# Three weight items in the opening of the feed-forwards, and the squares of two norms summed on TensorE

## The diff under test

Two things. In `ffn` the opening takes a third item, the gate item of hidden tile 1, at every x tile, into the first bank of the second pair; the loop behind it begins with the up item of that hidden tile. And in the feed-forwards of the second stack (`apart=True` in place of `adds=True`) the second pass of the squares is no longer added up by GpSimd with two products at the end: TensorE multiplies each of the eight tiles of squares with ones, one behind each x tile of the opening.

```diff
     def sums_after(self, pe):
-        self.sums(pe, self.passes - 1)
+        if not self.apart:
+            self.sums(pe, self.passes - 1)
+    def sum_after(self, pe, j):
+        if self.apart:
+            k, at = self.k, self.b_sq + (self.passes - 1) * KT
+            pe.wait_ge(k.sq_done.s, at + j + 1)
+            mm = pe.matmul(k.ps[:, 7, 0:T], k.ones[:, :], k.h[:, j, :], start=(j == 0), stop=(j == KT - 1))
+            if j == KT - 1:
+                mm.then_inc(k.sum_done.s, 1)
...
             for j in range(KT):
                 prep.here(pe, j)
-                for half in range(2):
-                    mm = product_both(pe, k.ps[:, gates[0][half], :], w.tile(half * ITEM + j), k.hp.tile(j),
+                for part in range(3):
+                    mm = product_both(pe, k.ps[:, gates[part // 2][part % 2], :], w.tile(part * ITEM + j), k.hp.tile(j),
                                       start=(j == 0), stop=(j == KT - 1))
                     if j == KT - 1:
                         mm.then_inc(k.item_used, 1)
+                prep.sum_after(pe, j)
             prep.x_read(pe)
             prep.sums_after(pe)
             for b in range(1, FT):
-                for half in range(2):
+                for half in range(1 if b == 1 else 0, 2):
...
     def second_ffn(layer, gates, following, into):
-        prep = Prep(k, ..., Prep.POST, ..., adds=True)
+        prep = Prep(k, ..., Prep.POST, ..., apart=True)
```

More of the change, by code:

```diff
@@ L269, with __init__ @@
     POST = 2
-    def __init__(self, k, gain_col, pending=0, post_col=None, cuts=True, adds=False, early=0, source=None):
+    def __init__(self, k, gain_col, pending=0, post_col=None, cuts=True, adds=False, early=0, source=None, apart=False):
         self.k, self.gain_col, self.pending, self.post_col = k, gain_col, pending, post_col
-        self.early, self.source = early, source
+        self.early, self.source, self.apart = early, source, apart
         self.ready, self.result, self.late, self.cuts, self.tail = k.x_ready, k.result, k.late, cuts, None
@@ L4144, in second_ffn @@
     def second_ffn(layer, gates, following, into):
-        prep = Prep(k, VEC_AT["norm_ffn_pre_2"] + KT * layer, Prep.POST, VEC_AT["norm_mix_post_2"] + KT * layer, adds=True)
+        prep = Prep(k, VEC_AT["norm_ffn_pre_2"] + KT * layer, Prep.POST, VEC_AT["norm_mix_post_2"] + KT * layer, apart=True)
         return ffn(k, prep, gates, following, into)
```

## What the kernel has to compute

```python
def first_block(x, ...):                       # 4 layers
    for i in range(DEPTH):
        h = rms_norm(x, norm_mix_g[i])
        ...                                    # mix: fourier, s5, attention, fourier
        x = x + mix.astype(x.dtype)
        h = rms_norm(x, norm_ffn_g[i])
        x = x + swiglu(h, ffn_w_gate_up[i], ffn_w_down[i]).astype(x.dtype)

def second_block(x, ...):                      # 2 layers
    for layer in range(DEPTH_2):
        h = rms_norm_2(x, norm_mix_pre[layer])
        ...                                    # m: hybrid, gated delta net
        x = x + rms_norm_2(m, norm_mix_post[layer])
        h = rms_norm_2(x, norm_ffn_pre[layer])
        x = x + rms_norm_2(swiglu_2(h, ffn_w_gate[layer], ffn_w_up[layer], ffn_w_down[layer]),
                         norm_ffn_post[layer])

def swiglu_2(h, w_gate, w_up, w_down):
    return (jax.nn.silu(h @ w_gate) * (h @ w_up)) @ w_down
```

## Baseline

| | |
|---|---|
| time, median of 3 (lowest to highest) | 2390.8 us (2383.34 to 2392.9) |
| profiled execution, its own time / its span | 2375.55 us / 2373.7 us |
| mean granted TensorE clock | 0.971 |
| TensorE matmuls (PE), busy | 2221.8 us, 94% |
| VectorE (DVE), busy | 1620.5 us, 68% |
| ScalarE (ACT), busy | 1302.2 us, 55% |
| GpSimd (POOL), busy | 932.1 us, 39% |
| chain that ended last, by engine | PE 76%, DVE 9%, POOL 6%, issue 5%, ACT 3% |

### Its profile

The page is one execution under the profiler, slowest core; times in us unless marked ns, Lnnn a source line. Parts: engine busy times, 40 slices in busy tenths (PEclk is TensorE's granted clock), DMA queues, the critical chain, the costliest instruction groups (busy, mean ns, idle before and its releaser), DMA issues.

```text
span 2373.7 us, 45911 instructions
## 1 busy us (share of the span) xinstructions
PE 2221.8 (94%) x17790; PEld 2022.3 (85%) x17790; DVE 1620.5 (68%) x2822; ACT 1302.2 (55%) x2272; POOL 932.1 (39%) x798
## 2 busy tenths in 40 slices
PE   7999877999999999899999999999998899998997
PEld 7999766988888998788888899788888888987886
DVE  3779897588631776687578756838867656546874
ACT  4543665466444666665456556646644455545662
POOL 1311598022168555421012147752214445455211
PEclk9999899999999999999999999999999889999999
DMA  5675300455636544355445554334563222223552
GB/s 189 206 206 186 100 2 1 142 186 187 202 133 185 162 135 133 126 190 194 147 146 191 197 174 151 131 116 151 188 199 122 75 88 84 89 87 127 188 198 94
DMA packets 103723, 344.59 MB, mean 145 GB/s; under 512 B 16176, under 2 KB 22000, under 8 KB 103136
## 3 DMA queue, kind: packets, MB, share of 16 engines
q1 hardware_dynamic: 102432, 339.16, 43.1%
q0 software_dynamic: 1088, 2.61, 0.5%
HBM read 340.56 MB, written 1.16 MB: 144 GB/s over the span
## 4 chain that ended last, share of the span: by engine, by line
PE 76%; DVE 9%; POOL 6%; issue 5%; ACT 3%; ACTq 0%; POOLq 0%; DVEq 0%
PE ps L177 23%; PE ps L176 11%; PE ps L164 10%; PE ps L165 10%; PE ps L166 10%; PE ps L174 2%; POOL s_parts L1518 2%; POOL lo L141 1%; PE ps L175 1%; POOL s_parts L1523 1%; POOL s_parts L1524 1%; DVE ps L2096 1%; ACT hi L102 1%; PE ps L1802 1%; DVE h_parts L373 1%
## 5 line engine op out<-in xcount | busy, mean ns | idle before, releaser
L102 ACT ACTIVATE hi<-raw 128x1024 fp32r<-128x1024 f32 x623 | 651.0, 1053 | 304.9 <-PE ps L177 151.8
L124 DVE TENSOR_TENSOR lo<-raw,hi 128x1024 fp32r<-128x1024 f32 x421 | 511.7, 1222 | 155.0 <-ACT hi L102 154.4
L141 POOL TENSOR_TENSOR lo<-raw,hi 128x512 fp32r<-128x512 f32 x384 | 496.1, 1319 | 283.2 <-ACT hi L102 282.9
L177 PE MATMUL ps<-h_parts,hi 128*128 128x512 f32 x1540 | 553.8, 398 | 0.0
L164 PE MATMUL ps<-h_parts,hi 128*128 128x256 f32 x1624 | 484.8, 299 | 29.8 <-POOL lo L141 9.9
L165 PE MATMUL ps<-h_parts,hi 128*128 128x256 f32 x1624 | 467.9, 288 | 0.0
L166 PE MATMUL ps<-h_parts,lo 128*128 128x256 f32 x1624 | 467.7, 288 | 0.0
L176 PE MATMUL ps<-h_parts,lo 128*128 128x256 f32 x1540 | 434.2, 282 | 3.5 <-DVE h_parts L373 3.5
L164 PEld LDWEIGHTS ps<-h_parts,hi 128*128 128x128 f32 x1624 | 320.0, 197 | 38.7 <-issue 14.2
L177 PEld LDWEIGHTS ps<-h_parts,hi 128*128 128x128 f32 x1540 | 291.7, 189 | 59.8
L165 PEld LDWEIGHTS ps<-h_parts,hi 128*128 128x128 f32 x1624 | 320.5, 197 | 0.6
(11 more groups left out here) (548 smaller groups left out, 4031.9 us busy)
## 6 DMA issues: line engine op xcount, KB each, us to landing
raw<-in_weights SPq DMA_DIRECT2D x623, 512.0 KB, 3.3
at_bias<-bias_group SPq DMA_DIRECT2D x64, 64.0 KB, 2.7
consts<-in_consts SPq DMA_DIRECT2D x1, 1314.5 KB, 10.5
s_cT<-in_s_b SPq DMA_DIRECT2D x1, 1024.0 KB, 7.8
s_cw<-in_s_c SPq DMA_DIRECT2D x1, 1024.0 KB, 9.9
s_parts<-in_s_bn SPq DMA_DIRECT2D x4, 256.0 KB, 9.4
s_cT<-s_rows POOLq DMA_DIRECT2D x16, 64.0 KB, 9.7
at_bias<-bias_groups SPq DMA_DIRECT2D x16, 64.0 KB, 2.7
```

Of the source, the lines that this page charges most:

```text
L102: act.activation(k.hi[:, item % CUT, :], k.raw[:, item % RAW, :], ACT.Copy).then_inc(k.item_rounded, 1)
L124: engine.tensor_tensor(k.lo[:, item % CUT, :], k.raw[:, item % RAW, :], k.hi[:, item % CUT, :].bitcast(F32), ALU.subtract)\
L141: ins = pool.tensor_tensor(k.lo[:, item % CUT, at], k.raw[:, item % RAW, at], k.hi[:, item % CUT, at].bitcast(F32), ALU.subtract)
L177: return pe.matmul(out, wh, both, start=False, stop=stop, **more)
```

## Timing with the edit

Change in run time: +0.62%.

The changed kernel takes 2401.7 us (median of 6 runs, 2395.7 to 2407.9) against 2388.9 us before (median of 6): ratio 1.0062, 95% interval 1.0039 to 1.0086, so it is slower, by 13 us between the medians. The profiled execution has a span of 2393.8 us, 20.1 us more than the one of before, at a mean granted clock of 0.966 against 0.971.

The account below looks back on a forecast made before the run. TensorE was taken to bound `ffn`'s steady loop, with the fifth item hanging on the norm's chain. 2390.8 us plus 15 us (8.4 first stack, 6.6 second) plus 4 us of clock gave 2410 us, range 2396 to 2419 us.

Parts of the forecast that it names:

- The mechanism: In `ffn`, the fifth weight item waits on the norm's 6.2 us chain; moving an item ahead starts it about 2.8 us later.
- Delay in the first stack: In three feed-forward openings, the third item delays the fifth item by about 2.8 us each, 8.4 us.
- Delay in the second stack: In two openings, the third item and six more products, less waits, cost about 3.3 us each, 6.6 us.
- the case against: Without GpSimd's adds x comes faster, waits hide item and products; kernel ends near 2386 us; no separate chance given.
- The clock: Pause before the fifth item may drop granted clock to 0.50: 1.5 us per feed-forward, 7.5 us, counted as 4 us.
- the base: The time of the kernel before, 2390.8 us, to which the forecast added its terms.

## Looking back

### Why the prediction was right

The forecast was 2410 us, slower, within 2396 to 2419 us; 2401.7 us were measured, slower by 13 us (ratio 1.0062). The mechanism was right. Of the three terms of the sum, the first stack's and the clock's were too large, and the second stack's came out near though its parts do not add up as they were summed.

**The main cause.** Each feed-forward begins with an opening (x tile by x tile), then the sum of squares, and from there a chain over root, reciprocal, scaling and silu to the cut of the fifth weight item, 6.2 us before and after the change. TensorE needs that item before it can go on. The change put one weight item more ahead of the sums, so the chain starts later, and left one item instead of two to cover it: TensorE's idle time in front of the fifth item went from 0.78 to 3.5 us, in five feed-forwards from 3.9 to 17.8 us. It is the order, not the amount of work: moving the sums behind the third item in the kernel before, with nothing else changed, gave the same 17.8 us of idle time and 2404 us, where the kernel before took 2388 us beside it. And it is that one dependency: cutting the fifth item ahead of the chain brought the changed kernel from 2402 to 2389 us and its idle time there from 17.8 to 9.1 us, in short pauses after which the clock did not fall.

**Delay in the first stack, 8.4 us forecast.** It was said that the third item makes each opening 2.8 us longer, since TensorE is busy in nearly all of it. Measured to the fifth item: 2.7, 1.0 and 1.8 us, 5.5 us in all. The mechanism held, the size only in the first opening, the one that was read: the row that showed TensorE busy throughout was taken at a granted clock of 0.50, and this opening ran at 0.79 before and 0.84 after. In the third both ran at 1.00. There the opening, with its two products with ones, took 7.3 us before and 9.1 us after. Two items are 5.9 us of work at 2.94 us each, so that with two TensorE had about 1 us to give, waiting for x (the low parts of its eight tiles take VectorE 5.7 us), though the profile shows it busy all the time; three items are 8.8 us of work and fill it. So a third item adds 1.8 us there, not 2.8. In the second, the kernel before ran its opening at a lower clock than the changed one, as the windows of TensorE show (before, then changed; busy us, (count), PEclk, DMA share, GB/s):

```profile
977.90:987.00 9.10, 8.64 (x38) 0.81 0.32 111
```

```profile
985.30:995.40 10.10, 9.92 (x53) 1.00 0.39 134
```

The kernel before needed 8.7 us for this opening; two kernels with the same opening of two items ran it at 1.00 and needed 8.2 us (products on TensorE) and 7.3 us (early cut). So 0.5 to 1.4 us of the 1.8 us missing there are the clock's doing, not the edit's, and the rest is the same spare time as in the third.

**Delay in the second stack, 6.6 us forecast.** 3.3 us each from the item and six more products, less waits; measured 3.2 us each (21.0 against 17.9 and 17.8 us). That the sum came so close is in part luck, for the parts do not add up as they were summed: the third item alone cost 0.7 us an opening and the products alone -0.6 and 0.4 us, since each nearly fits into TensorE's waits for x there (1.9 and 1.1 us in the two openings before), which the two together overfill. The products alone also speed up what TensorE waits for: without GpSimd's adds the low parts of the eight tiles of x start within 7.0 us on VectorE, not 9.4 us, which no term of the sum held (the case against did).

**The clock, 4 us forecast.** After the pause the granted clock went to 0.50, the 1.2 GHz level, for about 3 us in two of the five feed-forwards (the first and the third), 1.5 us each, so 3.2 us in the profiled execution, which is one draw. With the sums moved it fell in five of five, with the third item alone in four of five, after pauses of the same 3.5 us. (The Trainium skill, "TensorE: Matmul & The Clock Gate", Part 1, calls the number of matmuls at the low clock run-variable, because the window of observation runs freely and a kernel starts at any phase of it. That whether the clock falls after a like pause varies for the same reason would fit two, four and five of five; no run here shows it.)

**The total.** 5.5 + 6.3 + 3.2 = 15 us in the traces against 19 us forecast, so 4 of the 8 us by which 2410 us is too high are the terms above. 2 us are the base, 2390.8 us from three executions where six gave 2388.9 us. The last 2 us, 15 in the traces against 13 in the medians, are within the noise: executions of the same kernel differ by over 20 us with the clock.

**The case against** was that faster x would hide the third item and the products and save time, near 2386 us. Half of it happens: x is faster, and either part alone nearly vanishes in the second stack. But in the second stack the two together overfill the waits, and in the first the change leaves GpSimd's adds where they were (the low part of an x tile takes 950 ns there in the median, before and after), so x comes no faster, and there the third item alone costs 5.5 us ahead of the fifth item. Nor could a third item save time by fitting into the waits for x: the fifth item starts when its chain ends, so what is taken out of the cover only lengthens the idle time. With the third item alone the fifth item came 0.7 us later in the second stack, and yet the idle time before it was 3.5 us.

**What stays open.** The kernel with the products alone measured 2377.4 us against 2387.9 us (ratio 0.9972, interval below 1), though its openings gained 0.7 us in sum. Its median clock was 0.969 against 0.965, and this is where the gain lies: at equal clock, by the line through 35 executions of the kernel before (1.46 us per 0.001), it is 1.1 us faster, an estimate. With the early cut added the clock was 0.965 and there was no gain over the early cut alone; and the kernel before, given 1.3 us of useless products at its start, had 0.969 too and lies 1.0 us above the line. What is not settled is whether an edit can move the clock's drops in far stages for good, or whether such a clock is a draw.

The best measured here keeps the opening of two items and only cuts the fifth item ahead of the norm's chain: 2380.7 us against 2385.8 us, ratio 0.9982 with an interval of 0.9961 to 1.0003; its openings are 5.6 us shorter in sum in the traces, of which up to 1.4 us are a clock drop that the execution before had in one opening, and at equal clock it is 5.0 us faster by the same line.

### What to carry to other kernels

Before work is moved ahead of a synchronising step to fill an engine, look at what hangs behind that step: the filler is taken from the time that covered the chain, and the chain starts later by what the filler does not find free. A short wait that returns at the same place in every stage (0.78 us, five times) marks a chain that is already longer than its cover; shorten or detach it first (here a cut that needs nothing of the norm stood behind it in program order only). Two small additions that each nearly fit into an engine's slack can together cost far more than the sum of what they cost alone (here 0.7 us and about nothing, against 3.2 us). And where times scatter with the clock, compare two kernels at the same mean clock before looking for a cause in the edit; clock drops that the edit's own pauses bring are then left out and must be read from the trace.

### What was not expected of the hardware

- VectorE's scaled subtraction of 128 x 256 values took 472 to 484 ns alone and up to 955 ns beside GpSimd's adds, and its add of two such tiles (x and the normed result) 0.41 us alone and 0.75 us beside them, which together put 2.4 us into a stretch of 9.4 us.
- After pauses of 3.5 us the clock sometimes fell and sometimes not (two, four and five of five), and the loss where it did was 1.5 to 2.4 us. One kernel's executions ran from a mean clock of 0.959 (2396.6 us) to 0.974 (2373.5 us), about 1.46 us per 0.001, more than the change itself moved.
